# Rotary swap by VectorE, per-head products with the weights as the moving operand, and one half of a tile earlier in an 8-core encoder block

### Which function is being tuned?

```python
z = u @ W_in              # q, k, v | c_q, c_kv, k_rope | gates
qa = axial_rope(rmsnorm(q, q_norm), ang_r, ang_c)     # 8 heads of 128
ka = axial_rope(rmsnorm(k, k_norm), ang_r, ang_c)     # 2 heads of 128
qb = rmsnorm(cq, q_a_norm) @ w_q_b                    # 8 heads: 128 + 64 rotary
kv = rmsnorm(ckv, kv_a_norm) @ w_kv_b                 # w_kv_b = [w_k | w_v] by head
k_pe = axial_rope(kr, ...)                            # one rotary key of 64
ob = softmax([q_nope, q_pe] @ [k_nope, k_pe].T) @ v_b
```

### Which lines change?

1. `PLAN`: the first half of tile c2 comes ahead of the units of cq. ScalarE's and VectorE's squares of x are laid around its split, and three units of q come ahead of the turn of cq.
2. `rope`: for kr, q, k0 and k1 VectorE reads the other half of the head from the partitions where it lies and writes the product shifted across partitions (two instructions of 64 partitions, four of 32 for kr). The sine table is stored swapped. TensorE's swap stays for the query's rotary part alone ("pe"), with its own sine table.
3. w_k: the query is the stationary operand (128x64), w_k moves with 512 columns, two heads side by side. The result has tokens on partitions; it goes to `lat`, is turned by four transposes for each pair of heads in sweeps 0 to 3, and copied to `q_abs`.
4. w_v: `lat` is stationary (128x64), w_v moves with 128 columns, two heads side by side; the result is copied to `prob`, turned by four transposes and copied to `ob`. The last unit of ya comes behind this product.

```diff
-PLAN = [("c0", 0), ("c1", 0), ("c0", 1), ("c1", 1), ("cq", 0, 0, 8),
-        ("c2", 0), ("q", 0, 0, 5), ("c2", 1), ("q", 0, 5, 10),
+PLAN = [("c0", 0), ("c1", 0), ("c0", 1), ("c1", 1),
+        ("c2", 0), ("cq", 0, 0, 8), ("q", 0, 0, 5), ("c2", 1), ("q", 0, 5, 10),
...
-           PROB_SLOT: FIRST["yb", 0] + 1, **{XS_SLOT + i: _kv_end for i in range(LATE)}}
+           PROB_SLOT: FIRST["yb", 0] + 2, **{XS_SLOT + i: _kv_end for i in range(LATE)}}
...
+                elif s == PROB_SLOT:
+
+                    sp.wait_ge(ob_turned, 1)
...
+            kv_half("c2", 0)
             pe.wait_ge(x_g_made, 1)
             units("cq", 0, 0, 8, x_g)
-
-            kv_half("c2", 0)
             pe.wait_ge(x_added, KD // 2)
             mm(ps[:, BANK_SUM, :], mean_d[:], rope_a, start=True, stop=True).then_inc(x_total, 1)
+            units("q", 0, 0, 3, x_g)
             pe.wait_ge(mats_in, 16)
             turn_chunk("cq", 0)
-            units("q", 0, 0, 5, x_g)
+            units("q", 0, 3, 5, x_g)
...
-            mm(ps[:, KV_BANK["kr"], :], fold_kr, k_work, start=True, stop=True)
-            swap("kr", fold_swap, k_work, SEQ, kv_read, KV["kr"] + 1)
+            mm(ps[:, KV_BANK["kr"], :], fold_kr, k_work, start=True, stop=True).then_inc(kr_folded, 1)
...
-            swap("q", perm_a, flat_q, 8 * OWN, swap_in, 1)
...
-            swap("k0", perm_a, k_work, SEQ, swap_in, 2)
...
-            swap("k1", perm_a, k_work, SEQ, swap_in, 3)
...
-                for h in range(HEADS):
-                    first = (h % 4) * LORA + c * P
-                    last = mm(ps[:, 4 + c, h * OWN:(h + 1) * OWN], wk[h // 4][:, first:first + P],
-                              qb_t[:, h, :], start=True, stop=True)
+                for h in (2 * c, 2 * c + 1):
+                    rows = slice(h % 2 * OWN, (h % 2 + 1) * OWN)
+                    last = mm(ps[rows, 4 + c, :], qb_t[:, h, :], wk[h // 4][:, (h % 4) * LORA:(h % 4 + 1) * LORA],
+                              start=True, stop=True)
                 last.then_inc(absorbed, 1)
+
+            def q_abs_turn(m):
+
+                pe.wait_ge(abs_read, m + 1)
...
+                for c in range(KL):
+                    last = nc.tensor.transpose(ps[:, BANK_FOLD, c * P:(c + 1) * P], lat[:, m, c * P:(c + 1) * P], ident)
+                last.then_inc(q_abs_turned, 1)
...
+                if n < 4:
+                    q_abs_turn(n)
                 probs_turn(n)
...
+            values(SWEEPS - 1)
             units("ya", 1, 6, 7, oa)
-            values(SWEEPS - 1)
-            units("ya", 1, 7, 8, oa)
...
-                for h in range(HEADS):
+                for m in range(4):
                     for c in range(KL):
-                        first = c * 4 * P + (h % 4) * P
-                        last = mm(ps[:, BANK_SCORES, h * OWN:(h + 1) * OWN], wv[h // 4][:, first:first + P],
-                                  lat[:, c, h * OWN:(h + 1) * OWN], start=c == 0, stop=c == KL - 1)
+                        for h in (2 * m, 2 * m + 1):
+                            rows = slice(h % 2 * OWN, (h % 2 + 1) * OWN)
+                            first = c * 4 * P + (h % 4) * P
+                            last = mm(ps[rows, BANK_SCORES, m * P:(m + 1) * P], lat[:, c, h * OWN:(h + 1) * OWN],
+                                      wv[h // 4][:, first:first + P], start=c == 0, stop=c == KL - 1)
                 last.then_inc(ob_done, 1)
 
+            def ob_turn():
+
+                pe.wait_ge(ob_copied, 1)
+                pe.wait_ge(exp_done, SWEEPS)
+                for m in range(4):
+                    last = nc.tensor.transpose(ps[:, BANK_SCORES + 1, m * P:(m + 1) * P], prob[:, 0, m * P:(m + 1) * P],
+                                               ident)
+                last.then_inc(ob_turned, 1)
+
             project()
+            units("ya", 1, 7, 8, oa)
+            ob_turn()
             turn_chunk("ya", 1)
...
             split(3)
-            add_squares(0, 8)
+            add_squares(0, 3)
             split(4)
+            add_squares(3, 8)
...
-                copy(q_abs[:, c, :], ps[:, 4 + c, :], SCALE_B).then_inc(abs_read, 1)
+                copy(lat[:, c, :], ps[:, 4 + c, :], SCALE_B).then_inc(abs_read, 1)
...
+                if n < 4:
+                    q_abs_out(n)
...
+            act.wait_ge(ob_done, 1)
+            copy(prob[:, 0, :], ps[:, BANK_SCORES, :]).then_inc(ob_copied, 1)
             copy_out("ya", 1)
+            act.wait_ge(ob_turned, 1)
+            copy(ob[:], ps[:, BANK_SCORES + 1, :].rearrange("p (t s) -> p t s", t=HEADS)).then_inc(ob_made, 1)
...
-            act.wait_ge(ob_done, 1)
-            copy(ob[:], ps[:, BANK_SCORES, :].rearrange("p (t s) -> p t s", t=HEADS)).then_inc(ob_made, 1)
...
                 tt(a, src, cos, ALU.mult).then_inc(dve_chain, 1)
...
+                for first in range(0, P if shift else 0, 2 * shift or P):
+                    low, high = slice(first, first + shift), slice(first + shift, first + 2 * shift)
+                    for o, i in ((low, high), (high, low)):
+                        tt(b[o], src[i], sin[i], ALU.mult).then_inc(dve_chain, 1)
+                        done = count()
```

More of the change, by code:

```diff
@@ L169 @@
             PARTS[_n, _i] = len(PARTS)
-SWAPS = {n: i for i, n in enumerate(("kr", "q", "k0", "k1", "pe"))}
+ROPES = {"kr": (0, 1), "q": (1, 1), "k0": (2, 1), "k1": (3, 1), "pe": (4, 2)}
 SWEEPS = 8
@@ L212, in build @@
         gain_q = sb("gain_q", [P, 1])
-        mt = sb("mt", [P, 5 * P])
-        ident, perm_a, perm_b, fold_kr, fold_swap = (mt[:, i * P:(i + 1) * P] for i in range(5))
+        mt = sb("mt", [P, 3 * P])
+        ident, perm_b, fold_kr = (mt[:, i * P:(i + 1) * P] for i in range(3))
         fold2 = fold_kr[:, 0:OWN]
@@ L224, in build @@
         rstd_x = sb("rstd_x", [P, 1, SEQ])
-        rstd_c = sb("rstd_c", [P, 1, OWN])
+        rstd_c, pe_sin = sb("rstd_c", [P, 1, OWN]), sb("pe_sin", [P, 1, OWN])
         softmax = sb("softmax", [P, 6])
@@ L253, in build @@
         k_t, v = sb("k_t", [P, KV_HEADS, SEQ]), sb("v", [P, 4, KV_HEADS, P])
-        rc = sb("rc", [P, 4, SEQ // GRID_W + GRID_W])
+        rc = sb("rc", [P, 5, SEQ // GRID_W + GRID_W])
         with nc.sbuf_tensor("xs", [P, KD, 2, SEQ], F32R) as xs:
@@ L294, in build @@
         cq_normed, ckv_normed, gain_q_set = sem("cq_normed"), sem("ckv_normed"), sem("gain_q_set")
-        kv_read, swap_in, swapped, swap_read, roped = (sem("kv_read"), sem("swap_in"), sem("swapped"),
-                                                       sem("swap_read"), sem("roped"))
+        kv_read, kr_folded, normed, pe_swapped, pe_swap_read, roped = (
+            sem("kv_read"), sem("kr_folded"), sem("normed"), sem("pe_swapped"), sem("pe_swap_read"), sem("roped"))
         turned, turn_read = sem("turned"), sem("turn_read")
         absorbed, abs_read = sem("absorbed"), sem("abs_read")
+        q_abs_turned, q_abs_made, ob_copied, ob_turned = (sem("q_abs_turned"), sem("q_abs_made"), sem("ob_copied"),
+                                                          sem("ob_turned"))
         scores, max_done, exp_done, prob_done = sem("scores"), sem("max_done"), sem("exp_done"), sem("prob_done")
@@ L376, in squares @@
             return x_sum if n == 0 else sq[:] if n % 2 else ps[:, BANK_FOLD:BANK_FOLD + 2, :]
-        cos_a, sin_a, cos_b, sin_b = (tab[:, i] for i in range(4))
+        cos_a, sin_a, cos_b, sin_s = (tab[:, i] for i in range(4))
         block = ctx.enter_context(nc.Block())
@@ L421, in load @@
                     sp.wait_ge(scores, SWEEPS)
-                elif s in (CKV_SLOT, PROB_SLOT):
+                elif s == CKV_SLOT:
                     sp.wait_ge(o_done, SWEEPS)
+                elif s == PROB_SLOT:
+                    sp.wait_ge(ob_turned, 1)
                 elif s >= XS_SLOT:
@@ L493, in turn_chunk @@
                     pe.wait_ge(fold_read, CHUNK[c] - 1)
+                if c == ("ya", 0):
+                    pe.wait_ge(q_abs_made, KL)
                 for t in range(4):
@@ L548, in total @@
                 last.then_inc(sq_used, 1)
[L550 to L560, removed]
             pe.wait_ge(consts_set, 1)
@@ L651, in _ @@
                     turn_chunk("qb", 1)
-            swap("pe", perm_b, pe_work[:].rearrange("p t s -> p (t s)"), 4 * OWN, fold_read, CHUNK["qb", 1] + 1)
+            pe.wait_ge(fold_read, CHUNK["qb", 1] + 1)
+            pe.wait_ge(kv_read, KV["c2"] + 1)
+            mm(ps[:, BANK_SWAP, 0:4 * OWN], perm_b, pe_work[:].rearrange("p t s -> p (t s)"), start=True,
+               stop=True).then_inc(pe_swapped, 1)
             pe.wait_ge(fold_read, CHUNK["qb", 0] + 1)
@@ L666, in _ @@
                 else:
-                    pe.wait_ge(swap_read, len(SWAPS))
-                for h in range(HEADS):
-                    first = (h % 4) * LORA + c * P
-                    last = mm(ps[:, 4 + c, h * OWN:(h + 1) * OWN], wk[h // 4][:, first:first + P],
-                              qb_t[:, h, :], start=True, stop=True)
```

(83 more changed lines are left out.)

### What did one profiled run look like?

How to read it: one execution, slowest core, us unless ns; L and a number is a source line. 1 busy time by engine, 2 the same in 40 slices (tenths; PEclk the granted TensorE clock), 3 DMA queues, 4 the chain that set the end, 5 groups by cost and what they waited for, 6 DMA issues and landing times.

```text
span 819.1 us, 7994 instructions; the slowest of 8 cores (810.8 to 819.1 us)
## 1 busy us (share of the span) xinstructions
PE 643.0 (79%) x2858; PEld 279.0 (34%) x2858; DVE 134.6 (16%) x211; ACT 112.6 (14%) x179; POOL 11.7 (1%) x17
## 2 busy tenths in 40 slices
PE   3979999999999999997766676666666756566765
PEld 2746555555634673332211121121111211111213
DVE  3924254340221001020020000000000000000103
ACT  4712111110321120020111000000000000000112
POOL 0300000000000000000000000000000000000000
PEclk9999999999999999999999999999999999999998
DMA  8999969899999979999999999999999999999990
GB/s 204 320 338 341 334 212 306 272 308 314 342 345 341 320 271 312 338 338 341 327 332 343 340 339 328 335 341 334 337 342 333 342 336 337 335 337 337 333 329 34
DMA packets 37332, 259.05 MB, mean 316 GB/s; under 512 B 4272, under 2 KB 4528, under 8 KB 6832
## 3 DMA queue, kind: packets, MB, share of 16 engines
q1 hardware_dynamic: 37152, 258.29, 94.3%
q10 hardware_dynamic: 144, 0.26, 0.1%
HBM read 258.01 MB, written 0.52 MB: 316 GB/s over the span
## 4 chain that ended last, share of the span: by engine, by line
SPq 40%; PE 37%; DMA 20%; issue 2%; DVE 1%; ACT 1%; DVEq 0%; ACTq 0%
SPq L434 39%; PE ps L483 17%; DMA raw<-stream 7%; DMA prob_slot<-stream 5%; DMA w_slots<-stream 4%; DMA ckv_t<-stream 4%; PE ps L519 3%; PE ps L521 3%; PE ps L520 3%; PE ps L716 2%; PE ps L690 2%; PE ps L531 1%; PE ps L755 1%; PE ps L670 1%; SPq L386 1%
## 5 line engine op out<-in xcount | busy, mean ns | idle before, releaser
L483 PE MATMUL ps<-raw,h_f 128*64 128x512 f32 x304 | 75.6, 614 | 33.9 <-DMA raw<-stream 33.9
L829 ACT ACTIVATE evac<-ps 128x512 f32<-128x512 f32 x32 | 19.1, 597 | 473.6 <-PE ps L483 473.6
L519 PE MATMUL ps<-xs,w_split 128*128 128x512 f32 x128 | 53.4, 417 | 17.9 <-DVE xs L1130 14.2
L483 PE MATMUL ps<-raw,x_g 128*64 128x512 f32 x280 | 65.3, 600 | 0.9 <-DMA raw<-stream 0.9
L521 PE MATMUL ps<-xs,w_split 128*128 128x512 f32 x128 | 51.8, 404 | 0.0
L520 PE MATMUL ps<-xs,w_split 128*128 128x512 f32 x128 | 51.6, 403 | 0.0
L483 PEld LDWEIGHTS ps<-raw,h_f 128*64 128x64 f32 x304 | 21.2, 138 | 83.2 <-issue 83.1
L1161 DVE TENSOR_TENSOR g_work<-ps,rstd_wo 128x512 f32<-128x512 f32 x11 | 7.6, 692 | 241.3 <-PE ps L497 241.3
L483 PE MATMUL ps<-raw,h_act 128*64 128x512 f32 x128 | 31.0, 601 | 18.0 <-DMA raw<-stream 18.0
L483 PE MATMUL ps<-w_slots,h_f 128*64 128x512 f32 x120 | 30.5, 632 | 12.6 <-DMA w_slots<-stream 12.6
L519 PEld LDWEIGHTS ps<-xs,w_split 128*128 128x128 f32 x128 | 24.7, 193 | 33.2 <-issue 27.9
(11 more groups left out here) (265 smaller groups left out, 665.3 us busy)
## 6 DMA issues: line engine op xcount, KB each, us to landing
raw<-stream SPq DMA_DIRECT2D x111, 1024.0 KB, 24.7
w_slots<-stream SPq DMA_DIRECT2D x30, 1024.0 KB, 33.5
late<-stream SPq DMA_DIRECT2D x20, 1024.0 KB, 34.0
own_slot<-stream SPq DMA_DIRECT2D x16, 1024.0 KB, 26.8
tab<-stream SPq DMA_DIRECT2D x9, 1024.0 KB, 34.1
work<-stream SPq DMA_DIRECT2D x9, 1024.0 KB, 33.7
x<-stream SPq DMA_DIRECT2D x9, 1024.0 KB, 34.1
ckv_t<-stream SPq DMA_DIRECT2D x9, 1024.0 KB, 33.9
```

The source lines that it names most:

```text
L483: last = mm(acc(c)[rows, :], stationary[:, kt, :], weights[:, k * N:(k + 1) * N], start=j == 0, stop=j == units_of(c) - 1)
L519: mm(bank, hi[:, cols], xs[:, kt, 0, :], start=kt == 0, stop=False)
L829: return nc.scalar.activation(o, i, ACT.Copy, scale=scale)
```

### What were the times without the change?

| what | before |
| --- | --- |
| time, median of 3 runs | 815.72 us |
| profiled execution, its own time | 820.71 us |
| its span, slowest core | 819.1 us |
| TensorE busy | 643.0 us (79%) |
| VectorE busy, ScalarE busy | 134.6 us, 112.6 us |
| read from HBM | 258.01 MB, 316 GB/s over the span |
| DMA busy share by slice of 20.5 us, slices 5 to 9 | 6, 9, 8, 9, 9 tenths |
| block with c2: issued, landed | 23.85 us, 48.83 us |
| longest waits of SyncE for a slot of attention | o_done 10.8 us, absorbed 7.3 us, ob_done 6.9 us |

### What did the forecast say?

The prediction took the weight stream to bound the last 490 us and TensorE to set the pace before. Gains of 4.5, 3.4, 1.6 and 1.3 us sum to 10.8 us, giving 805 us, range 800 to 811 us.

### Did it help?

The kernel now needs 1.4% less time.

The changed kernel takes 0.9858 of the time before, with a 95% interval of 0.9834 to 0.9881. Against 815.6 us, the middle of the two runs before that are compared, this is 804.1 us: 11.6 us less (9.7 to 13.5). Of the six runs of each kernel four were slow (after the change 823.85 to 828.81 us, at a granted clock of 0.95 to 0.96 on the longest cores), so the plain medians are 831.46 us before and 824.26 us after, and only the other two of each are compared.

The account below looks back on a forecast made before the run.

Parts of the forecast that it names:

- TensorE sets the pace ahead of about 305 us, and a microsecond there is a microsecond at the end: Before 305 us the ring is full; a microsecond taken from TensorE takes one from the end, while stream gaps remain.
- some 17 us: Gaps of the weight stream over slices 5 to 9, put at some 17 us, with 4.4 us more at 300 us.
- c2's half fills a gap: 4.5 us: Early, TensorE idles about 3.5 us for c2, then a low clock costs 1.7 us; c2's half first saves 4.5 us.
- a part for q's blocks coming late: After c2's earlier half the stream limits the units of q, so 4.5 us of the 5.2 are taken.
- Four swaps leave TensorE: 3.4 us: Four swaps of 0.86 us each leave TensorE, 3.4 us in all.
- about 4 us more: VectorE takes about 4 us more for the swaps, but is only half busy, and the splits are three ahead.
- w_k 1.6 us and w_v 1.3 us net: w_k product from 7.09 to 3.5 us, w_v from 7.30 to about 5.3; after turns, 1.6 and 1.3 us net.
- A unit now covers its copy: At the w_v product a unit covers the copy of its result, counted within w_v's 1.3 us net.

### Why was the prediction right, and where it was not?

The prediction was 805 us with a range of 800 to 811, and the runs compared give 804.1 us. Direction and size were right, and so was the mechanism at its base. But one step failed: moving the last unit of ya behind the w_v product was counted as a gain for TensorE, and it held back the weight stream. The time won by the w_v product was put too low as well. The two errors partly cancelled, so that the sum came this close is in part luck.

The main cause of the 11.6 us: until the first unit of the second branch's projection (yb, near 300 us) TensorE sets the pace and the weight stream stands at full slots now and then; behind it the stream alone sets the pace. In the two traces the change takes 13.3 us of TensorE's time ahead of that point: 5.5 us from c2's earlier half, 3.6 us from the four swaps, 4.25 us from the two products (medians of eight cores). The span behind that point was 510.5 us with all of the change and 510.8 us with c2's half alone, though TensorE's lead was 7 us smaller there. The largest share, by the middle values, is c2's half: alone it made the kernel 5.7 us faster (ratio 0.993, 0.9904 to 0.9955), and with it taken back out of the whole change 6.4 us of the 11.6 were left.

Point by point:

- **TensorE sets the pace ahead of about 305 us, and a microsecond there is a microsecond at the end.** Right for time won early; the last step below is where it did not hold. A lead won early could also have been swallowed where the slots are full; then c2's half alone would have gained nothing, and it gained 5.7 us. The room for it, the gaps of the stream from 102 to 205 us, was put at some 17 us; by the DMA shares of those five slices (0.68, 0.94, 0.85, 0.91, 0.99) it was 12.9 us. That figure is no term of the sum.
- **c2's half fills a gap: 4.5 us.** Right in kind, and if anything sized low. TensorE stood idle until 51.6 us on the slowest core and then ran four microseconds at a granted clock of 0.57; both are gone, at a clock of 1.00. The lead is 5.5 us by the median core (the tile kr starts at 90.9 us instead of 96.4). But among the traces of kernels with the old order that start varies from 94.5 to 96.4 us, so 4.5 us is not refuted. The prediction took off a part for q's blocks coming late; in the trace of after the units of cq and q run without a wait (eight units of cq in 7.02 us). What it left out is that before the change TensorE had waited not only 3.5 us for c2, but also 1.4 us for the blocks of cq ahead of it (core 7; the wait stands in brackets):

```profile
43.02 1.94 PE L483 MATMUL ps<-raw,x_g 128*64 128x512 f32 x8 [0.19 <-DMA raw<-stream]
46.14 1.94 PE L483 MATMUL ps<-raw,x_g 128*64 128x512 f32 x8 [1.18 <-DMA raw<-stream]
51.57 0.47 PE L519 MATMUL ps<-xs,w_split 128*128 128x512 f32 x1 [3.49 <-DVE w_split L1063]
```

It also did not name what the gain hangs on: with c2 ahead in the stream but all squares of x ahead of its split on VectorE, kr started at 98.4 us, later than before, and the kernel gained 3.1 us instead of 11.6.
- **Four swaps leave TensorE: 3.4 us.** Right. Kr to w_k went from 116.59 to 113.02 us, and alone the part gave 4.3 us (2.9 to 5.8). VectorE's "about 4 us more" was 4.1 us and cost nothing that shows, as argued.
- **w_k 1.6 us and w_v 1.3 us net.** The product with w_k was sized right (3.5 us forecast, 3.58 measured). That with w_v was put at 5.3 us, a figure given without its working, and took 3.65. Together with their turns the two shortened TensorE's stretch by 4.25 us, not 2.9. The page TensorEngine Tiling (Array Packing) of the Trainium skill, under "When to Use Tiling", advises for a moving operand of 64 columns to swap the operands and to tile the columns twofold. Both products were of this kind. The same page puts the speedup at up to 2x ("Theoretical Speedup"), and the trace agrees: 7.09 to 3.58 us, 7.30 to 3.65 us.
- **"A unit now covers its copy."** This is the step that failed. The unit does cover the copy of the w_v product, for 0.7 us of TensorE. But this last unit of ya is also the last reader of one slot of the ring, and SyncE issues in order: the next block is issued 4.6 us behind the start of w_v instead of at its start, and the blocks behind it are some 1.4 us or more late (the second goes out 5.0 us behind the start instead of 3.6). With the two products alone, the unit behind w_v, the kernel gained only 2.4 us (1.1 to 3.8) though TensorE's stretch from w_k to yb was 4.25 us shorter. With the same products and the unit put back ahead of w_v it gained 5.3 us (3.9 to 6.6), though TensorE then needed 0.7 us more up to yb; the stream's idle time from 272 to 312 us fell from 3.0 to 0.2 us. The two intervals just fail to meet, so the direction is shown and the size is rough. The prediction counted TensorE's time at a place where the stream was already at a standstill, and there it is the issue of the next block that counts.

That the whole change gained 11.6 us and not its 13.3 us of lead fits this loss, but the difference lies inside the interval (9.7 to 13.5); a kr that started late in the one trace of before would explain a part of it too, and the unit was not moved back in the whole change. So this part stays open. The shares of the time that c2's half, the swaps and the products gained alone add up to 0.0153, against 0.0142 for the whole, which is inside the intervals as well.

### What carries over to other kernels?

Where a stream of weights fills a ring of slots, find the point up to which the compute engine sets the pace. Here time taken from it ahead of that point was kept to the end, even though the slots filled in between; but near a standstill of the stream, order the work by which instruction frees the next slot, not by which gap of the engine it fills. A load moved earlier is worth only what the engines that prepare it can deliver: move their work with it, or the wait changes its name. A product whose matmuls have 64 moving columns took half the time here with the operands swapped and two matmuls side by side, in fp32; it pays if turning the result back costs less than what is won.

### What did the runs show of the hardware?

- A VectorE instruction of 32x512 or 64x512 elements took as long as one of 128x512 (688, 686 and 684 ns), also with its output on other partitions than its inputs. Cutting it by partitions saves nothing, and shifting costs nothing beyond it.
- Column halves side by side were worth a full factor of two at only 128 moving columns. Sixteen matmuls of 128 columns on the whole array took 3.77 us before the change (the line below, two records each), 0.24 us each. The 32 of w_v with 128 columns, two side by side, took 3.65 us, 0.11 us each. The same 3.77 us show where the old form lost: its matmuls of 64 columns took 0.23 us each (32 in 7.30 us), nearly as long as those with twice the columns. The swap makes the matmuls wide, and the halves side by side make up for using half the array.

```profile
285.93 3.77 PE ps L716 x32
```

- In a window of 4 us without a matmul the granted clock was 0.52, and 0.50 in the next 4 us, in which c2 began to run, which is the lower of TensorE's two levels (1.2 of 2.4 GHz); matmuls then followed each other at 0.43 us, and at 0.23 once the clock was back. A wait of a few microseconds cost more than itself.
